# Gather issue held by picks and free slots alone, without a bound on gathers in flight

## What was changed

The third wait ahead of a gather is removed, with its two constants. The waits for picks and for the slot stay, and so do those of all consumers. The order of the gathers, the number of slots and the data moved are the same. Up to 28 gathers can now be in flight at any n.

```diff
-GATHER_LEAD, LED_FROM = 8, 40
...
                     else:
                         pool.wait_ge(S["rows_added"], PE_ROWS.index(j) + 1)
-                if n >= LED_FROM:
-                    landed = n - GATHER_LEAD
-                    pool.wait_ge(rows_loaded[landed % ROWS], 16 * (landed // ROWS + 1))
                 g.indirect_dma_start(rows(n), None, u_tab if table == "u" else v_tab,
```

## The computation

```
def peer_ffn(x, wq, sub_keys, u_tab, v_tab):        # tables: 16384 x 1024
    q = (xc @ wq).reshape(T, 8, 2, 128)
    s = einsum('thpd,hpnd->thpn', q, sub_keys)
    v1, i1 = top_k(s[:, :, 0], 16);  v2, i2 = top_k(s[:, :, 1], 16)
    vals, pos = top_k(v1[..., :, None] + v2[..., None, :], 16)
    e = i1[pos // 16] * 128 + i2[pos % 16]
    g = softmax(vals)
    act = gelu(einsum('td,thkd->thk', xc, u_tab[e]))
    return einsum('thk,thkd->td', g * act, v_tab[e])
```

## The kernel as it stood

| | |
|---|---|
| time, median of 3 (lowest to highest) | 281.2 us (280.49 to 282.13) |
| profiled execution: its own time | 278.55 us |
| its span, slowest core (0); cores 0 to 7 | 276.8 us; 276.8, 274.4, 272.1, 271.0, 274.7, 273.5, 276.6, 275.0 |
| DMA over the span | 87.72 MB, mean 317 GB/s |
| of it gathers (q0, software) / the rest (q1) | 33.56 MB / 53.89 MB |
| busy: PE, DVE, ACT, POOL | 59%, 51%, 22%, 27% |
| chain that ended last | PE 36%, DMA 29%, POOL 12%, issue 8%, DVE 8%, ACT 4% |

### Profiler output for the unedited kernel

The page is one execution under the profiler, slowest core; times in us unless marked ns, Lnnn a source line. Parts: engine busy times, 40 slices in busy tenths (PEclk is TensorE's granted clock), DMA queues, the critical chain, the costliest instruction groups (busy, mean ns, idle before and its releaser), DMA issues.

```text
span 276.8 us, 4228 instructions; the slowest of 8 cores (271.0 to 276.8 us)
## 1 busy us (share of the span) xinstructions
PE 163.2 (59%) x1641; PEld 110.9 (40%) x1641; DVE 142.3 (51%) x372; ACT 62.1 (22%) x117; POOL 75.7 (27%) x98
## 2 busy tenths in 40 slices
PE   0899968949999999999764832200014230003834
PEld 0488747828878858777431610100001000000311
DVE  0371558998513110122420498588977359776330
ACT  2608594085123161721000300120020000000000
POOL 4030020000030000000000167577775027687500
PEclk9999997986999999999997595555557555555696
DMA  7999999999999999999999999999999969999981
GB/s 224 300 312 328 338 337 334 347 333 347 339 334 342 334 332 341 337 342 334 340 330 343 341 333 311 319 335 329 329 332 320 349 247 276 300 310 333 323 300 43
DMA packets 17220, 87.72 MB, mean 317 GB/s; under 512 B 2184, under 2 KB 2476, under 8 KB 10672
## 3 DMA queue, kind: packets, MB, share of 16 engines
q1 hardware_dynamic: 7984, 53.89, 58.0%
q0 software_dynamic: 9216, 33.56, 37.0%
HBM read 87.31 MB, written 0.13 MB: 316 GB/s over the span
## 4 chain that ended last, share of the span: by engine, by line
PE 36%; DMA 29%; POOL 12%; issue 8%; DVE 8%; ACT 4%; another core or an unknown queue 1%; POOLq 0%; ACTq 0%; DVEq 0%
PE ps L369 13%; DMA mixers<-in_u_tab,mixers 9%; PE ps L362 8%; DMA ring<-in_units 7%; POOL mixers L1296 6%; PE ps L401 6%; POOL ring L1296 6%; DMA mixers<-in_v_tab,mixers 4%; DMA ring<-in_v_tab,mixers 4%; DMA ring<-in_u_tab,mixers 4%; DMA xin<-in_x 2%; DVE mixers L959 2%; PE ps L458 1%; PE ps L555 1%; PE ps L440 1%
## 5 line engine op out<-in xcount | busy, mean ns | idle before, releaser
L669 PE MATMUL ps<-ring,mixers 128*32 128x256 f32 x80 | 9.9, 608 | 63.2 <-DMA ring<-in_v_tab,mixers 32.1
L369 PE MATMUL ps<-ring,xin 128*128 128x256 f32 x192 | 46.4, 404 | 0.0
L1296 POOL DMA_INDIRECT mixers<-in_u_tab,mixers x20 | 20.8, 1042 | 81.7 <-DVE mixers L1183 75.3
L369 PEld LDWEIGHTS ps<-ring,xin 128*128 128x128 f32 x192 | 38.8, 204 | 6.0
L669 PEld LDWEIGHTS ps<-ring,mixers 128*32 128x32 f32 x80 | 2.5, 144 | 70.0 <-issue 32.8
L1161 DVE CUSTOM_DVE_ANT_0 mixers<-mixers 128x1024 f32<-128x1024 f32 x20 | 24.6, 1229 | 6.1 <-DMA mixers<-in_u_tab,mixers 4.2
L401 PE MATMUL ps<-ring,mixers 128*32 128x256 f32 x256 | 18.2, 419 | 11.4 <-DMA ring<-in_units 7.4
L1296 POOL DMA_INDIRECT ring<-in_v_tab,mixers x20 | 20.8, 1042 | 7.0 <-issue 5.8
L401 PE MATMUL ps<-ring,xin 128*32 128x256 f32 (+2 forms) x384 | 20.9, 363 | 0.3 <-issue 0.3
L701 ACT ACTIVATE mixers<-ps 128x256 f32<-128x256 f32 (+8 forms) x30 | 12.0, 400 | 39.6 <-PE ps L369 15.6
L1296 POOL DMA_INDIRECT ring<-in_u_tab,mixers x12 | 12.2, 1016 | 19.0 <-DMA mixers<-in_u_tab,mixers 14.2
(11 more groups left out here) (280 smaller groups left out, 236.0 us busy)
## 6 DMA issues: line engine op xcount, KB each, us to landing
ring<-in_units SPq DMA_DIRECT2D x45, 1024.0 KB, 19.7
ring<-in_units SPq DMA_DIRECT2D x4, 1036.0 KB, 21.6
xin<-in_x SPq DMA_DIRECT2D x1, 1028.0 KB, 5.6
mixers<-in_keys SPq DMA_DIRECT2D x1, 1024.0 KB, 18.2
mixers<-in_u_tab,mixers POOLq DMA_INDIRECT x20
ring<-in_v_tab,mixers POOLq DMA_INDIRECT x20
ring<-in_u_tab,mixers POOLq DMA_INDIRECT x12
mixers<-in_v_tab,mixers POOLq DMA_INDIRECT x12
```

The costliest lines, as they stand in the source:

```text
L369: last = mm(o[:, a * 256:(a + 1) * 256], xn[:, k, a * P:(a + 1) * P], w[:, k, :], start=(k == 0), stop=(k == KD - 1))
L669: last = mm(o[j * NQ:(j + 1) * NQ, 0:256], row_w[:, i, :], rows(n)[:, j * 256:(j + 1) * 256], start=(i == PE_ROWS[0]), stop=(i == PE_ROWS[ ...
L1296: g.indirect_dma_start(rows(n), None, u_tab if table == "u" else v_tab, bass.IndirectOffsetOnAxis(ap=e_u[:, i:i + 1], axis=0)).then_inc(ro ...
```

## Expected

It took the kernel from about 175 us as bound by gather bytes. Removing the dip gives 1 to 3 us; with half the gain lost to a longer tail, about 1.5 us remains: 279.7 us, range 277.0 to 283.5.

## Timing with the edit

Slower: a run takes 0.75% more time than it did.

The changed kernel is slower: the ratio to the kernel before is 1.0075, with a 95% interval of 1.0050 to 1.0099, from 22 runs of each taken in turn. The plain medians are 280.37 and 279.84 us; they include runs in which one die was disturbed, and the ratio leaves those out. Two later series gave 1.0111 (1.0052 to 1.0171) and 1.014 (1.0075 to 1.0204) for the same kernel. The profiled execution took 279.29 us, with a span of 277.5 us on its slowest core, core 6.

The account below looks back on a forecast made before the run.

Parts of the forecast that it names:

- the gather stage is bound by bytes, and the end is the last landing: From about 175 us, DMA engines full at 320 to 340 GB/s; last gather lands at 272.9 us, then 1.1 us TensorE and store.
- the dip behind the wait: Six slices from 223.4 us, after gather 40's wait: lost transfer 3.2 us on core 0, 0.8 on core 6, almost none on core 3.
- 1 to 3 us: Gain in the slowest core's time from removing the dip alone.
- half of the gain would be lost to a longer tail: At the end, engine spread lasts without the wait; half the gain counted lost, leaving about 1.5 us.
- some 20 to 27 gathers would be in flight: After the change GpSimd issues the rest behind free slots, 20 to 27 gathers in flight, no engine dry before the end.
- The other side, slower with 283.5 us: Spread grows over 24 further gathers, slots free late, tail outgrows the dip's return by some 5 us; slower given 0.26.
- VectorE and TensorE have room: Both have idle time between rows, so neither becomes the bound after the change.

## Afterwards

### Why the prediction was wrong

**The main cause.** The kernel became slower by 0.75% (1.0050 to 1.0099) because a gather counts as landed only when the last of 16 DMA engines has delivered, and the removed wait had been keeping those engines together. At gather 39 the first and the last engine were 11.9 us apart on core 0, with and without the wait; at gather 40 they were 5.1 us apart with it and 10.6 without. Without it the average engine finished the last gather 2.0 us earlier (267.8 to 265.8 us, mean over the cores, one execution of each kernel). But the last engine fell from 2.9 to 4.6 us behind the average one, so on average the end moved by only 0.3 us. On the core that sets the time it was worse: core 6 went from 4.1 to 6.9 us behind, and its last landing from 273.1 to 274.1 us. With only the first of the 24 waits put back the kernel took 1.003 times the time before (0.9989 to 1.007), where the changed kernel run beside it took 1.0111 (1.0052 to 1.0171): 284.8 us against 287.2, and 283.9 before. The two intervals overlap a little. The rival, that more gathers in flight slow the transfers themselves, does not fit: from gather 40 to 63 the average engine needed 35.6 to 36.1 us after the change and 36.1 to 38.5 before (cores 0 to 3).

**That the gather stage is bound by bytes, and the end is the last landing.** Right in the bytes, and short in the landing. The engines moved 330 GB/s on average ahead of the pause (300 to 361 in single slices of core 0), but the landing that ends the kernel is that of the latest engine of the slowest core, which the GB/s of all 16 together does not show.

**That the dip behind the wait was worth 3.2 us on core 0, 0.8 on core 6 and almost nothing on core 3.** Right as a reading: the dip disappeared, and the average engine finished 4.2, 1.8 and 0.1 us earlier on these three. To turn that into "1 to 3 us" for the slowest core was the first mistake, as it let core 0 stand for it. The slowest core was core 6 in 12 of the 15 runs of the changed kernel behind the ratio, and its dip was a small one.

**That half of the gain would be lost to a longer tail.** This is the step that failed. The mechanism was named, engines finishing at different times with the wait letting the late ones catch up, but its size was set at 1.6 us by halving. The average lateness of the last engine grew by 1.7 us against a mean gain of 2.0, so nearly all was lost even on the average core. On core 6 it grew by 2.8 us against a gain of 1.8. Gain and loss had to be set against each other on one core, the one that ends last, and that core had a small gain and the greatest loss.

**That some 20 to 27 gathers would be in flight.** Wrong, without effect on the sum. When gather 40 went out, 12 or 13 earlier ones had not fully landed, and 14 to 17 when the last did (cores 0 to 3). GpSimd issued one gather every 1.4 to 1.7 us, so its own pace held the number down and not the free slots.

**The other side, slower with 283.5 us.** That is 2.3 us above the 281.2 us it started from, close to the measured loss, but partly by luck. On core 6 the tail did grow by more than the average engine gained, though by 2.8 us and not by 5. The rest of its mechanism is not what happened. The spread did not grow over the 24 gathers: on cores 0 to 3 it was 10.6, 11.0, 8.4 and 10.7 us at gather 40 and 8.6, 10.7, 5.5 and 8.9 at the last. It had built up before gather 40 in both kernels, and the wait had closed it. And slots freed late had no part in the end, as GpSimd had issued the last gather 22.9 us before it landed on core 6.

**That VectorE and TensorE have room.** Right. After the last landing core 6 needs the same 0.68 us of TensorE and 0.42 us of VectorE in both kernels.

The prediction forecast 279.7 us, 1.5 us under a median of three runs; the kernel was slower by the ratio, about 2 us.

Why does waiting help at all, when it makes engines idle? The latest engine moves faster while others are idle. At the end of the kernel before, on core 6, TensorE waits for the last three gathers in turn, in steps of 1.25 us (TensorE timeline, 269 to 274 us):

```profile
270.65 0.64 PE L669 MATMUL ps<-mixers 128*32 128x256 f32 x8 [0.80 <-DMA mixers<-in_v_tab,mixers]
...
271.90 0.64 PE L669 MATMUL ps<-mixers 128*32 128x256 f32 x8 [0.18 <-DMA mixers<-in_v_tab,mixers]
273.14 0.64 PE L669 MATMUL ps<-mixers 128*32 128x256 f32 x8 [0.60 <-DMA mixers<-in_v_tab,mixers]
```

The increments show the same step on nearly every core. From gather 60 to 63 the sixteenth increment came every 1.24 to 1.28 us on seven of the eight cores before and on all eight after, while more and more of the others were already done. From gather 40 to 56, with all engines at work, one took 1.6 to 1.8 us before (cores 4 to 7) and 1.5 to 1.7 after (cores 0 to 3). In the removed pause, gathers 36 to 39, it took 1.4 us on average over the eight cores; at the same place without the pause 1.8 (cores 0 to 3). So a late engine catches up in a pause. Without one its backlog is worked off after the others have finished, when nothing is left to overlap it. The records do not name the engine of an increment, so that the sixteenth is always the same engine is assumed.

The Trainium skill, "DMA: Bandwidth & Descriptors", section "Why a DMA increments its semaphore by 16 and not by 1", says that a DMA runs on up to 16 engines that finish independently, and that only the full 16 means that all data has landed. The trace agrees that they finish apart: the 16 increments of the last gather lay over 3.3 to 5.7 us before and over 5.5 to 11.3 us after. The same page, under "Latency and other measured facts", says that engines 7 and 15 are usually slower than the others. The records used here do not name the engine of an increment, so no run shows whether the late one is one of them.

**What stays open.** In the single profiled executions the last landing of core 6 moved by 1.0 us, and the ratio says about 2 us; in a later set of runs the mean span of core 6 grew by 3.3 us (275.4 us in three runs, 278.7 in four). A pause that ignores landings and is neither too short nor too long was tried three times and not hit, so it is not shown that any pause of that length would do. Nor is it shown which of two things keeps the engines together after gather 40, that the spread was closed once, or that fewer gathers are in flight: 7 to 10 with the one wait put back (cores 4 to 7), 12 to 17 without it (cores 0 to 3). Near the end of the kernel a pause does not pay: put ahead of the eighth gather from the end, and waiting for a gather only four back, it cut the average lateness from 4.7 to 1.6 us but cost 3.1 us of transfer on the slowest core, and the kernel took 1.0124 times the time before (1.0048 to 1.0199, three runs).

### What to carry to other kernels

When one stage is bound by DMA and each transfer is split over 16 engines, read the last increment and not only the GB/s: a bound on the transfers in flight can be worth more as a meeting point for the engines than it costs in idle bandwidth. One such point in the middle of the stage gave back most of it here (1.003 against 1.0111), and one near the end gave back nothing that could be measured (1.0124). And size gain and loss on the core that is slowest, not a gain on one core and a loss on another.

### What the runs showed that was not expected

- One engine of 16 can be 4 us behind the fifteenth: on core 6 after the change, 270.0 and then 274.1 us. In a later execution of the same kernel it was 5.3 us on that core.
- The engines drift apart in the first 40 gathers, and the spread then stays: on cores 0 to 3 after the change 3.5 to 5.5 us at gather 8, 8.4 to 11.0 at gather 40, 5.5 to 10.7 at gather 63.
- The drift is fast: from a common start, 2.7 to 5.6 us of spread after 23 gathers (cores 4 to 7 of a kernel in which GpSimd held back gather 40 for 16 to 24 us, so that nearly all engines ran empty first).
- The same GpSimd copy of 128x256 took 0.45 us each on core 4 and 1.22 on core 1 of one execution (five copies, 2.25 and 6.10 us), and 0.73 to 1.10 on the cores of another with 22. Why was not tried; a hold made of copies is not a clock.
